# A mixer with prompt and sample tiles: the sample tile's input half modulated on GpSimd, and the work around it put in another order

### What is the reference?

```python
def _modulate(x, shift, scale):
    return _layer_norm(x) * (1 + scale) + shift
...
def _project(h, w_in, pos, sgu_g, sgu_b):
    z = h @ w_in
    q, k, v, zu, zv = jnp.split(z, [...])
    q, k = _rotary(q, pos), _rotary(k, pos)
    u = jax.nn.gelu(zu)
    gv = _layer_norm(jax.nn.gelu(zv), sgu_g, sgu_b)      # also an output, for the samples
    return q, k, v, u, gv
...
mod = jax.nn.silu(c) @ w_ada + b_ada                      # six parts: shift, scale, gate, twice
mix = concat(window_attention(q, k, v), u * (tril(w_s) @ gv + b_s)) @ w_o
x = _post(x, mix, gate1, ln1_g, ln1_b)                    # layer norm of alpha * x + gate1 * mix
x = _post(x, _ffn(_modulate(x, shift2, scale2), ...), gate2, ln2_g, ln2_b)
```

### What does the change do?

For the sample tile ScalarE copies the first half of the transposed input from PSUM to a buffer (xa0), and GpSimd multiplies by the scale and adds the shift, in period 8, between the bias of tile 6 and the gate values of tile 8; VectorE modulates the other half alone. In period 8 VectorE takes the statistics of tile 10 ahead of the evacuation of tile 9's input. The first half of the close of tile 8 stands at the end of period 9, ahead of the masking of the cached scores, not in period 10. In period 10 TensorE projects v ahead of the values of the samples, and ScalarE takes the gelu of v first and the copy of the samples' values and the closing norm of tile 8 later. adaLN chunk 9 goes from period 10 to 11. The samples' gv output is written to and stored from xa0.

```diff
--- before.py
+++ after.py
@@ -81,7 +81,7 @@
 
 
 
-ADA_IN = {4: (6,), 5: (7,), 6: (8,), 10: (9,), 12: (10,), 13: (11,)}
+ADA_IN = {4: (6,), 5: (7,), 6: (8,), 11: (9,), 12: (10,), 13: (11,)}
 
 GATE_IN = 3
 
@@ -350,7 +350,7 @@
         s_silu, s_siluTp, s_sT, s_sTe, s_adamm, s_ada = (sem("s_silu"), sem("s_siluTp"), sem("s_sT"), sem("s_sTe"),
                                                          sem("s_adamm"), sem("s_ada"))
 
-        s_mvx, s_rsx, s_xn, s_xT, s_xa, s_xd = sem("s_mvx"), sem("s_rsx"), sem("s_xn"), sem("s_xT"), sem("s_xa"), sem("s_xd")
+        s_xc, s_xp, s_mvx, s_rsx, s_xn, s_xT, s_xa, s_xd = sem("s_xc"), sem("s_xp"), sem("s_mvx"), sem("s_rsx"), sem("s_xn"), sem("s_xT"), sem("s_xa"), sem("s_xd")
 
         s_zq, s_vf, s_rot, s_kTp, s_kT = sem("s_zq"), sem("s_vf"), sem("s_rot"), sem("s_kTp"), sem("s_kT")
 
@@ -421,7 +421,10 @@
             def load_xa(q):
                 slot, n = x1_stored(q)
                 e.wait_ge(d_x1[slot], n)
-                if q in (1, 2):
+                if q == 0:
+                    e.wait_ge(s_xp, 1)
+                    e.wait_ge(d_osgv, 16)
+                elif q in (1, 2):
                     e.wait_ge(s_xn2, q)
                 elif q == SQ + 2:
 
@@ -495,7 +498,7 @@
                     load_xa(1)
                 if p == SMP:
                     e.wait_ge(s_gv, 1)
-                    e.dma_start(out=sgv, in_=gvf).then_inc(d_osgv, 16)
+                    e.dma_start(out=sgv, in_=xa0[:, 512:1024]).then_inc(d_osgv, 16)
             load_res(0)
             load_res(1)
 
@@ -609,7 +612,18 @@
                 if p == SMP:
 
                     e.wait_ge(s_gvb, m)
-                    e.tensor_tensor(out=gvf, in0=gvf, in1=sgu_gb[:, 512:1024], op=ALU.add).then_inc(s_gv, 1)
+                    e.tensor_tensor(out=xa0[:, 512:1024], in0=gvf, in1=sgu_gb[:, 512:1024], op=ALU.add).then_inc(s_gv, 1)
+
+            def modulate_input():
+
+                e.wait_ge(s_xc, 1)
+                tmp = xa0[:, 0:512].rearrange("p (c b t) -> p c b t", b=16, t=8)
+                own.done(e.tensor_tensor(out=tmp, in0=tmp, in1=modT[:, 1, 0:4, 1:17].unsqueeze(3).broadcast_to([128, 4, 16, 8]),
+                                         op=ALU.mult))
+                own.settle()
+                e.wait_ge(s_zu, SMP - 1)
+                e.tensor_tensor(out=hT[:, 0:4, :].rearrange("p c (b t) -> p c b t", t=8), in0=tmp,
+                                in1=modT[:, 0, 0:4, 1:17].unsqueeze(3).broadcast_to([128, 4, 16, 8]), op=ALU.add).then_inc(s_xp, 1)
 
             own.done(e.memset(mhalf[:], -0.5))
             for c in range(4):
@@ -668,6 +682,8 @@
                     terms_gv(p)
                 if mixed(a):
                     x1_bias(a)
+                if p == SMP - 1:
+                    modulate_input()
                 if p < NPOS:
                     gate_values(p)
                 if p + 2 < NPOS:
@@ -745,6 +761,8 @@
             def project_qkv(p):
                 e.wait_ge(s_xa, xa_count(p))
                 e.wait_ge(s_xd, p + 1)
+                if p == SMP:
+                    e.wait_ge(s_xp, 1)
                 if p:
                     project(0, 512, bank(0))
                 else:
@@ -1015,13 +1033,15 @@
                     ada_gate(5, p)
                     e.wait_ge(s_ada, ADA_NO[5])
                 if p - 1 == SMP:
+                    project_v(p)
                     values_samples()
                 elif late:
                     values(p - 1)
                 if late:
                     gating(p - 1)
                 if early:
-                    project_v(p)
+                    if p - 1 != SMP:
+                        project_v(p)
                     transpose_qk(p)
                     for c in ADA_IN.get(p, ()):
                         if c // 2 in (2, 5):
@@ -1083,6 +1103,7 @@
 
                 e.wait_ge(s_xT, p + 1)
                 if p == SMP:
+                    e.copy(out=xa0[:, 0:512], in_=bankbf(5)[:, 0:512]).then_inc(s_xc, 1)
                     return
                 if p == 0:
                     e.wait_ge(s_ada, ADA_NO[3])
@@ -1163,7 +1184,7 @@
                 m = p
                 e.wait_ge(s_zv, m)
                 if p == SMP + 1:
-                    e.wait_ge(d_osgv, 16)
+                    e.wait_ge(s_gv, 1)
                 if m > 1:
                     e.wait_ge(s_gvb, m - 1)
                 e.activation(out=gvf, in_=bank(5), func=AF.Gelu_apprx_tanh).then_inc(s_gl, 1)
@@ -1243,15 +1264,18 @@
                 if p == 1:
                     copy_vector(2)
                     copy_vector(3)
-                if p - 1 == SMP:
-                    copy_values_t()
                 if p - 1 in PREP:
                     norm_h2(PREP[p - 1])
-                if mixed(p - 2) and early:
+                if mixed(p - 2) and early and p - 1 != SMP:
                     norm_close(p - 2)
                 if early:
                     gelu_v(p)
+                if p - 1 == SMP:
+                    copy_values_t()
+                if early:
                     copy_qk_t(p)
+                if p - 1 == SMP:
+                    norm_close(p - 2)
                 if p in KEYS_IN:
                     copy_cache_t(KEYS_IN[p])
                 if early:
@@ -1316,8 +1340,6 @@
                 else:
                     e.wait_ge(s_zu, p - 1)
                 if p == SMP:
-                    own.done(modulate_samples(hT[:, 0:4, :], bankbf(5)[:, 0:512], 0, 0, 4, mtmp))
-                    own.settle()
                     ins = modulate_samples(hT[:, 4:8, :], bankbf(0)[:, 0:512], 0, 4, 8, mtmp)
                 else:
                     for c in range(4, 8):
@@ -1474,10 +1496,6 @@
                 if half:
                     own.settle()
                     e.bn_aggr(out=mv[:], in_=st[:, 0:12]).then_inc(s_mv, 1)
-
-            def close_mixer(p):
-                close_half(p, 0)
-                close_half(p, 1)
 
             def gated(g, f):
                 n = NF * g + f
@@ -1604,7 +1622,9 @@
                     ada(4)
                     ada(5)
                 if mixed(p - 2) and early:
-                    close_mixer(p - 2)
+                    if p - 1 != SMP:
+                        close_half(p - 2, 0)
+                    close_half(p - 2, 1)
                 if p == NPOS:
                     close_half(p - 2, 0)
                 if early:
@@ -1627,17 +1647,21 @@
                 for c in ADA_IN.get(p, ()):
                     if c // 2 == 5:
                         ada(c)
+                if p + 1 == SMP:
+                    stats_x(p + 2)
                 if p + 1 < NPOS:
                     evac_x(p + 1)
-                if p + 2 < NPOS:
+                if p + 2 < NPOS and p + 1 != SMP:
                     stats_x(p + 2)
                 if p in PREP:
                     stats_h2(PREP[p])
                 if p == SMP:
+                    close_half(p - 1, 0)
                     mask_cached()
             gated(0, 0)
             gated(0, 1)
-            close_mixer(NPOS - 1)
+            close_half(NPOS - 1, 0)
+            close_half(NPOS - 1, 1)
 
             for g, qs in enumerate(GROUPS):
                 if g:
```

### What did one profiled run look like?

How to read it: one execution, slowest core, us unless ns; L and a number is a source line. 1 busy time by engine, 2 the same in 40 slices (tenths; PEclk the granted TensorE clock), 3 DMA queues, 4 the chain that set the end, 5 groups by cost and what they waited for, 6 DMA issues and landing times.

```text
span 867.3 us, 15512 instructions; the slowest of 8 cores (856.1 to 867.3 us)
## 1 busy us (share of the span) xinstructions
PE 776.2 (89%) x5227; PEld 436.0 (50%) x5227; DVE 431.8 (50%) x912; ACT 335.6 (39%) x581; POOL 255.6 (29%) x349
## 2 busy tenths in 40 slices
PE   0267988988899798998999999999999999999995
PEld 0223444554454454564546654665466546654872
DVE  3312475867676767623265326531653165316416
ACT  2135567986696888524202310331033103310210
POOL 1413267766576766640010001000100010001001
PEclk9998999999999999999999999999999999999998
DMA  9999979981129994699514001300240023002201
GB/s 147 151 171 185 151 93 186 189 185 53 65 93 197 189 200 109 133 210 190 99 73 146 2 1 73 147 2 1 73 146 2 1 73 122 1 1 73 74 2 48
DMA packets 48871, 87.98 MB, mean 101 GB/s; under 512 B 9477, under 2 KB 29925, under 8 KB 48762
## 3 DMA queue, kind: packets, MB, share of 16 engines
q0 software_dynamic: 33888, 37.62, 31.6%
q1 hardware_dynamic: 14906, 49.37, 17.3%
HBM read 106.25 MB, written 20.32 MB: 146 GB/s over the span
## 4 chain that ended last, share of the span: by engine, by line
PE 58%; DMA 16%; DVE 10%; issue 6%; POOL 4%; ACT 4%; DVEq 1%; SPq 0%; POOLq 0%; ACTq 0%
PE ps L965 18%; PE ps L938 16%; PE ps L942 16%; DMA RX<-xp 5%; DMA RX<-w_up 3%; DMA W<-w_in 3%; PE ps L742 3%; DVE RX L1464 2%; DVE ps L1460 2%; PE ps L712 1%; DVE st L1290 1%; DMA RX<-xs 1%; PE ps L903 1%; DMA expsink<-sinks 1%; DMA RR<-xp 1%
## 5 line engine op out<-in xcount | busy, mean ns | idle before, releaser
L1209 ACT ACTIVATE sg<-ps 128x384 f32<-128x384 f32 (+1 forms) x132 | 62.1, 471 | 332.8 <-PE ps L938 332.8
L1489 DVE TENSOR_TENSOR RH<-sg,ps 128x384 bf16<-128x384 f32 (+1 forms) x132 | 70.1, 532 | 175.8 <-PE ps L942 135.8
L965 PE MATMUL ps<-W,RH 128*128 128x512 bf16 x704 | 152.9, 379 | 0.0
L742 PE MATMUL ps<-W,RH 128*128 128x512 bf16 (+1 forms) x552 | 124.0, 376 | 5.2 <-ACT gate L1226 1.4
L965 PEld LDWEIGHTS ps<-W,RH 128*128 128x128 bf16 x704 | 68.8, 98 | 82.4
L551 POOL TENSOR_SCALAR rsP<-mvP 128x1 f32<-128x1 f32 x17 | 14.6, 861 | 292.7 <-DVE mvP L1292 286.3
L938 PE MATMUL ps<-RH,RX 128*128 128x384 bf16 (+1 forms) x528 | 92.8, 319 | 2.7 <-DMA RX<-w_up 2.2
L942 PE MATMUL ps<-RH,RX 128*128 128x384 bf16 (+1 forms) x528 | 92.7, 319 | 0.0
L942 PE MATMUL ps<-RH,WA 128*128 128x384 bf16 (+1 forms) x528 | 91.9, 317 | 0.0
L938 PE MATMUL ps<-RH,WA 128*128 128x384 bf16 (+1 forms) x528 | 91.9, 317 | 0.0
L742 PEld LDWEIGHTS ps<-W,RH 128*128 128x128 bf16 x552 | 54.8, 103 | 62.0 <-issue 21.5
(11 more groups left out here) (173 smaller groups left out, 981.1 us busy)
## 6 DMA issues: line engine op xcount, KB each, us to landing
RX<-w_ada POOLq DMA_DIRECT2D x12, 1024.0 KB, 22.8
RR<-x1d SPq DMA_DIRECT2D x24, 512.0 KB, 3.6
x1d<-RX SPq DMA_DIRECT2D x17, 512.0 KB, 7.7
yp<-RR SPq DMA_DIRECT2D x15, 512.0 KB, 2.6
RX<-xp SPq DMA_DIRECT2D x12, 512.0 KB, 8.9
xa<-x1d SPq DMA_DIRECT2D x10, 512.0 KB, 5.4
W<-w_down POOLq DMA_DIRECT2D x1, 3584.0 KB, 36.1
WA<-w_gate POOLq DMA_DIRECT2D x1, 2816.0 KB, 28.0
```

Source lines behind the costliest of these rows:

```text
L742: ins = e.matmul(out=out[:, 0:w], lhsT=hT[:, k, :], rhs=w_in_sb[:, k, c0:c0 + w], start=(k == 0), stop=(k == 7))
L965: ins = e.matmul(out=bank(b + half), lhsT=hidT[:, f, t * 128:(t + 1) * 128], rhs=wd_sb[:, f, half * 512:(half + 1) * 512], start=(f == 0), ...
L1209: e.activation(out=sg[:, (f % 2) * 384:(f % 2) * 384 + N], in_=bank(2 * (f % 2))[:, 0:N], func=AF.Silu).then_inc(s_si, 1)
L1489: e.tensor_tensor(out=hidT[:, f, 0:N], in0=sg[:, (f % 2) * 384:(f % 2) * 384 + N], in1=bank(2 * (f % 2) + 1)[:, 0:N], op=ALU.mult).then_in ...
```

### How long did it take before?

| | |
|---|---|
| time, median of 3 runs | 866.74 us |
| the profiled execution: its own time, its span | 869.24 us, 867.3 us |
| spans of the eight cores | 856.1 to 867.3 us |
| busy over the span: PE, VectorE, ScalarE, GpSimd | 776.2, 431.8, 335.6, 255.6 us |
| PE busy from 150 to 200 us, granted clock | 45.66 of 50.00 us, 1.00 |
| PE busy from 200 to 220 us, granted clock | 16.33 of 20.00 us, 0.91 |
| PE busy from 220 to 242 us, granted clock | 18.26 of 22.00 us, 0.92 |
| PE busy from 242 to 355 us, granted clock | 102.69 of 113.00 us, 0.97 |
| first matmul of q of tiles 9, 10, 11, 12 | 201.24, 218.88, 240.12, 253.77 us |
| one projection of 8 matmuls of 512 columns, undisturbed | 1.89 us |
| VectorE, half a close of tile 8 in period 10, start to start | 222.82 to 225.15 us |

### Did it help?

Change in run time: -0.68%.

The changed kernel takes 859.54 us (median of 6 runs) beside 867.66 us for the kernel before (median of 6); the ratio is 0.9932, with a 95% interval of 0.9911 to 0.9953. By this ratio the change takes 5.9 us off 867, and by its interval 4.1 to 7.7. The ratios leave slow runs out; the medians quoted here do not.

What follows compares the result with a forecast made beforehand. TensorE was taken to bound the mixer, waiting for others in periods 9 and 10. Terms: 0.5 us lost, 2.0, 1.0, 1.5 and 2.0 gained, 1.0 for waits elsewhere: 5 us off, 861.5 us, range 857 to 867.

Steps and rivals of the forecast that it cites:

- Period 9, 2.0 of 2.51 us go, 0.5 us lost ahead of q: Period 9: TensorE's 2.51 us wait for tile 9's rotation loses 2.0 us; q of tile 9 starts 0.5 us later.
- gating to wait about 0.5 us for GpSimd: Period 9: GpSimd, taking half the modulation after its bias, still owes the gate values, so gating waits about 0.5 us.
- The statistics in VectorE's idle time: Period 9: with half the modulation gone and statistics in idle time, tile 7's close and the rotation come some 2.5 us earlier.
- The clock, 1 us: Period 9: the projection behind the rotation wait took 3.58 us, usually 1.89, at a lowered clock; may give back 1 us.
- The projection of v fills TensorE's wait of 1.5 us for the masking of the cached scores: Period 10: projecting v fills TensorE's wait for the mask, gaining 1.5 us.
- The half close brings the rotation 2.3 us earlier and 2.0 us go: Period 10: half a close in VectorE's 3.51 us idle time brings the rotation 2.3 us earlier; 2.0 us gained of 2.11.
- Chunk 9 moves its cost to period 11 and gains nothing itself: Periods 10 to 11: chunk 9's 0.98 us of matmuls is paid in period 11, where TensorE is full; no gain itself.
- 1.0 us lost to waits elsewhere: In the sum of terms: 1.0 us is set against the gains for waits that come up elsewhere.
- Weight loads move with the mixer: Stage's end: weight loads are released by the mixer's own progress, so they should move with it.

### Why was the prediction right?

The forecast was 861.5 us, 5 us off, in a range of 857 to 867; measured were 859.54 us and 5.9 us off. The main cause of the outcome is that VectorE had less to do in front of the rotations of q and k, for which TensorE waited: GpSimd took half of the samples' input, and half of tile 8's close went into VectorE's idle time. With these two parts alone, and the statistics, the order of v and chunk 9 as before, the kernel took 859.07 us, 0.9925 of the kernel before on the same chip (0.9896 to 0.9954); the full change had 0.9932. A distance below is the time from the start of one tile's transposes of q and k to that of the next, as the mean of the eight cores. Step by step:

- **Period 9, 2.0 of 2.51 us go, 0.5 us lost ahead of q: right in size.** The wait for the rotation of tile 9 fell to 0.27 us and the one ahead of q grew from 0.93 to 1.49 us. With GpSimd's half and the statistics both put back, the 2.51 us returned and the time was 2.8 us up. The mean distance from tile 8 to tile 9 fell by 1.52 us, where the forecast comes to 1.5. The forecast also expected gating to wait about 0.5 us for GpSimd; it did not wait, as the gate values ended 0.6 us ahead of it.
- **The statistics in VectorE's idle time: credited with a share they do not have.** With them alone put back the distance from tile 8 to tile 9 was 16.15 us against 16.26. With GpSimd's half put back as well it was 18.11, so the gain of the step above is GpSimd's half. Ahead of the modulation they stand still for tile 10's load (1.32 us in the slowest core), and behind it VectorE is not what TensorE waits for.
- **The clock, 1 us: right.** The projection behind the rotation wait of tile 9 went from 3.58 to 1.89 us. On the six cores of the kernel before where the granted clock was 0.91 to 0.93 from 202 to 222 us, the distance from tile 9 to 10 was 19.9 us, on the two at 1.00 it was 17.9. Of these 2.0 us, 0.4 are the masking of the cached scores (2.09 us against 1.71), so an estimate for the clock is 1.6 us on six of eight cores, 1.2 us of the mean. No core of the changed kernel fell there: all eight distances are 15.1 to 15.2 us. One period on, the clock fell on all eight cores before and on four after (0.86 from 214 to 226 us), and these four took 16.8 us from tile 10 to 11 and the others 15.8. That was no part of the forecast.
- **The projection of v fills TensorE's wait of 1.5 us for the masking of the cached scores: this step failed.** With the order of v undone in the changed kernel the time did not go up (0.9925 against 0.9932), and the distance from tile 9 to 10 was 15.19 against 15.14 us. TensorE then waits 0.66 us for the mask, and its wait of 0.61 us for the rotation is gone, since the rotation ends when it ends. Of the 1.51 us, 0.74 us went because the masking took 1.35 us in place of 2.09 in the slowest core, which no term of the forecast had. That came with GpSimd's half: with the half close put back the masking still took 1.35 us, with both halves of the modulation back on VectorE 1.7 to 2.3 us. Waits in a row ahead of one late piece are not added: filling the first lengthens the next.
- **The half close brings the rotation 2.3 us earlier and 2.0 us go: right.** With it alone undone TensorE waited 2.92 us for the rotation and not 0.61, the distance from tile 9 to 10 grew by 2.32 us, to 17.46, and the time by 2.2 us.
- **Chunk 9 moves its cost to period 11 and gains nothing itself: right within half a microsecond.** The distance from tile 11 to 12 grew by 0.82 us, and was 13.54 us again with the chunk in its old period, where TensorE then waited 1.10 us for the chunk's evacuation. The distance from tile 12 to 13 fell by 0.55 us, and was 17.50 us again with the chunk back.
- **1.0 us lost to waits elsewhere: the waits came, the loss did not.** The new waits are 1.02 us for the copy of the samples' values on every core and 0.41 us for the gating product on four. They stand between the transposes of tiles 10 and 11, from where chunk 9 had gone and where the clock now fell on four cores and not on eight. The distances from tile 10 to tile 13 changed by -0.30, +0.82 and -0.55 us, -0.03 in all.
- **Weight loads move with the mixer: right.** The sum over the periods fell by 5.79 us and the time by 5.9, and from tile 13's transposes to the end the kernel took 588.9 us before and 589.2 after.

So the total came out near in part by luck. From tile 9 to tile 10 the forecast had 4.5 us: 1.0 for the clock, 1.5 for v and 2.0 for the half close. Measured were 4.24 us, and they are other terms: about 1.2 for the clock, nothing for v, 2.3 for the half close, and 0.64 for the masking, whose mean over the cores fell from 1.99 to 1.35 us. The loss of 1.0 us that did not come is why 5.0 us were forecast and 5.8 measured.

### What carries over to other kernels?

Find the one late piece that a row of waits ends in, and shorten what stands ahead of it on its own engine; work put into an earlier wait of the waiting engine only moves the wait. Before a piece is moved ahead in an engine's fixed order, look at when its data lands: a load that was in time for the old place may stop the engine at the new one. When several small moves are made at once, a run with the two likeliest alone tells more than the total.

### What did the runs show of the hardware that was not expected?

Operations of VectorE and GpSimd delayed each other. Timeline of VectorE in the kernel before, core 6, period 8: the same modulation twice.

```profile
196.53 2.89 DVE L1306 TENSOR_TENSOR RH<-sg,modT 128x512 bf16<-128x512 f32 x1
199.53 0.69 DVE L1303 TENSOR_TENSOR sg<-ps,modT 128x512 f32<-128x512 bf16 x1
200.32 0.78 DVE L1306 TENSOR_TENSOR RH<-sg,modT 128x512 bf16<-128x512 f32 x1
```

The add of two arrays in SBUF took 2.89 us while GpSimd's bias ran (2.35 us, 196.53 to 198.88 us), and 0.78 us behind it. The product with one input in PSUM took 0.69 us both times, the second time while an operation of GpSimd ran (198.84 to 200.55 us). The masking's 2.09 us in the kernel before (220.81) overlapped the first of these operations of GpSimd; the other two are those around the masking of the changed kernel (213.71), core 2:

```profile
220.55 1.26 POOL L612 TENSOR_TENSOR RH<-RH,RR 128x512 f32<-128x512 f32 x1
...
212.72 1.27 POOL L610 TENSOR_TENSOR RH<-RH,RR 128x512 bf16<-128x512 f32 x1 [0.20 <-POOL RH L606]
214.13 2.07 POOL L615 TENSOR_TENSOR xa<-RH,RR 128x512 f32<-128x512 f32 x1
```

Before, the masking began 0.26 us behind GpSimd's operation and ended 1.09 us after it. In the changed kernel it began 0.28 us ahead of the end of GpSimd's operation, took 1.35 us and so ended 1.07 us after it, and GpSimd's next one took 2.07 us in place of 1.26. The Trainium skill, "SBUF — State Buffer", section "Who interferes with whom", says that a VectorE instruction with two SBUF inputs and a GpSimd instruction that reads SBUF exclude each other, the second to issue waiting in full. The masking agrees, with 1.09 and 1.07 us left behind the end of GpSimd's operation; the add of 2.89 us does nearly, with 0.54 us left behind the 2.35 us of the bias, where it took 0.78 later.

The clock does not fall on every core after the same wait: after 2.49 to 2.51 us of waiting on every core, six cores of the kernel before showed a granted clock of 0.91 to 0.93 from 202 to 222 us and two showed 1.00. Behind waits of 1.23 to 1.50 us ahead of q in the changed kernel none fell. But behind two shorter waits close together, 0.60 to 0.62 and 1.01 to 1.02 us in period 10, four of its cores fell: on core 0 TensorE was busy for 0.58 us of the 2.00 from 216 to 218 us, and the clock was 0.50 from 220 to 222 us. Core 2, with the same two waits and 0.45 us busy from 218.50 to 220.50 us, stayed at 1.00. With half of tile 8's close put back into period 10, the clock fell on all eight cores behind their waits of 2.92 us (0.62 to 0.81 from 219 to 228 us). So the length of one wait does not tell whether the clock will fall.
